# Splitting the top-k picking of a gather kernel into blocks between groups of dots, over two heads

**Profiler page.** One profiled execution on the slowest core, in us unless ns is written; L12 is line 12 of the kernel. 1 busy time (PEld: TensorE's weight loads), 2 busy tenths in 40 slices (PEclk: granted clock), 3 DMA queues, 4 the chain that ended last, 5 costly groups with the idle time before them and its releaser, 6 DMA issues.

```text
span 4039.8 us, 37582 instructions
## 1 busy us (share of the span) xinstructions
PE 3307.8 (82%) x8088; PEld 1560.1 (39%) x8088; DVE 2284.5 (57%) x5112; ACT 1154.3 (29%) x3148; POOL 1218.9 (30%) x1180
## 2 busy tenths in 40 slices
PE   6999999999887787777787777778778777777786
PEld 2444444444433333333333333333333333333332
DVE  4435540003666666656666666666666666666664
ACT  3036540000122332322232223223222323232232
POOL 1000000002344343333433344334334334444342
PEclk8999999999989898998988898889889888999888
DMA  7301011113799999989998999899989989999997
GB/s 267 117 37 38 17 39 52 37 44 125 293 369 381 361 377 364 358 349 356 378 361 351 363 379 367 343 357 377 362 343 367 370 345 360 382 361 383 354 370 300
DMA packets 173709, 1166.98 MB, mean 289 GB/s; under 512 B 23079, under 2 KB 23207, under 8 KB 40782
## 3 DMA queue, kind: packets, MB, share of 16 engines
q0 software_dynamic: 147456, 1073.81, 67.3%
q1 hardware_dynamic: 26190, 92.52, 6.2%
HBM read 1157.83 MB, written 8.42 MB: 289 GB/s over the span
## 4 chain that ended last, share of the span: by engine, by line
PE 46%; DMA 27%; DVE 12%; issue 7%; ACT 3%; POOL 2%; DVEq 1%; ACTq 1%; POOLq 0%; SPq 0%
DMA xs<-in_uv,idx_stage 25%; PE bank L1291 21%; PE bank L1107 17%; DVE lru L1003 6%; PE bank L1239 3%; DMA lru<-in_uv,idx_stage 1%; POOL xs L491 1%; PE bank L1176 1%; PE bank L1261 1%; ACT diag L673 1%; ACT wrow L667 1%; PE bank L1081 1%; ACTq L669 1%; DVE cand_rep L987 1%; DVE cand_rep L984 1%
## 5 line engine op out<-in xcount | busy, mean ns | idle before, releaser
L1291 PE MATMUL bank<-lru,diag 128*128 128x512 f32 x2048 | 1125.7, 712 | 538.2 <-ACT diag L673 538.2
L1291 PE MATMUL bank<-xs,diag 128*128 128x512 f32 x2048 | 910.2, 597 | 82.5 <-ACT diag L673 81.8
L491 POOL DMA_INDIRECT lru<-in_uv,idx_stage x512 | 564.9, 1103 | 1312.0 <-PE bank L1291 1224.3
L1003 DVE SCALAR_TENSOR_TENSOR lru<-lru,wgt 128x1024 bf16<-128x1024 f32 x512 | 617.8, 1224 | 605.2 <-DMA lru<-in_uv,idx_stage 567.8
L1291 PEld LDWEIGHTS bank<-lru,diag 128*128 128x128 f32 x2048 | 459.9, 231 | 1136.9 <-ACT diag L673 575.9
L1003 DVE SCALAR_TENSOR_TENSOR lru<-xs,wgt 128x1024 bf16<-128x1024 f32 x512 | 620.3, 1225 | 271.1 <-DMA xs<-in_uv,idx_stage 258.1
L491 POOL DMA_INDIRECT xs<-in_uv,idx_stage x512 | 562.9, 1099 | 489.7 <-PE bank L1291 396.9
L1291 PEld LDWEIGHTS bank<-xs,diag 128*128 128x128 f32 x2048 | 378.7, 190 | 572.5 <-issue 428.6
L664 ACT ACTIVATE gact<-dots 128x4 f32<-128x4 f32 x256 | 52.6, 205 | 1847.7 <-DVE lru L1003 1847.7
L1107 PE MATMUL bank<-hT,wgt 128*128 128x512 f32 (+1 forms) x1280 | 530.7, 575 | 10.8 <-ACT lru L630 4.9
L673 ACT ACTIVATE diag<-consts,wrow 128x128 f32<-128x128 f32 x1024 | 332.7, 390 | 97.0 <-PE bank L1291 61.4
(11 more groups left out here) (202 smaller groups left out, 2437.7 us busy)
## 6 DMA issues: line engine op xcount, KB each, us to landing
ybT<-in_w_mod SPq DMA_DIRECT2D x10, 2048.0 KB, 7.8
wgt<-in_w_in SPq DMA_DIRECT2D x36, 512.0 KB, 4.1
lru<-in_uv,idx_stage POOLq DMA_INDIRECT x512, 7.9
xs<-in_uv,idx_stage POOLq DMA_INDIRECT x512, 10.1
hT<-in_wq SPq DMA_DIRECT2D x10, 512.0 KB, 8.6
hT<-in_w_mod SPq DMA_DIRECT2D x2, 2048.0 KB, 18.1
xs<-in_x SPq DMA_DIRECT2D x2, 2048.0 KB, 13.3
wgt<-in_wl SPq DMA_DIRECT2D x8, 512.0 KB, 6.3
```

Source lines behind the costliest of these rows:

```text
L491: pool.indirect_dma_start(out=ring[k % RING], out_offset=None, in_=t_in["uv"], in_offset=bass.IndirectOffsetOnAxis(ap=idx_stage[:, k:k + 1 ...
L1003: last = STT(dot_junk[:, k % 2, :], ring[k % RING][:, 0:D], 1.0, h2_cur, ALU.mult, ALU.mult, accum_out=dots[:, k:k + 1])
L1291: last = mm(bank[c][:, :], diag[:, k % BATCH, :], ring[k % RING][:, D + c * H:D + (c + 1) * H], start=False, stop=False, skip_group_check= ...
```

**Starting point.**

| | before |
|---|---|
| time, median of three | 4046.83 us |
| span of the profiled execution | 4039.8 us |
| PE busy | 3307.8 us (82%) |
| DVE busy | 2284.5 us (57%) |
| ACT busy | 1154.3 us (29%) |
| POOL busy | 1218.9 us (30%) |
| DMA queue of the gathers | 1073.81 MB, 67.3% of 16 engines' span |
| chain that ended last | PE 46%, DMA 27%, DVE 12%, issue 7%, ACT 3% |
| dots (L1003), both halves of the ring | 1024 of them, 1238.1 us busy |

**Task.**

```python
def peer_block(xb, wq, keys, u_tab, v_tab):
    T = xb.shape[0]
    q = (xb @ wq).reshape(T, PEER_HEADS, 2, PEER_HALF_DIM).astype(jnp.float32)
    s = jnp.einsum('thpd,hpkd->thpk', q, keys.astype(jnp.float32))
    sv, si = lax.top_k(s, PEER_TOPK)                      # 16 of 128 keys, twice
    cand = (sv[:, :, 0, :, None] + sv[:, :, 1, None, :]).reshape(T, PEER_HEADS, PEER_TOPK * PEER_TOPK)
    cidx = (si[:, :, 0, :, None] * N_KEYS + si[:, :, 1, None, :]).reshape(T, PEER_HEADS, PEER_TOPK * PEER_TOPK)
    top_s, pos = lax.top_k(cand, PEER_TOPK)               # 16 of 256 pairs
    eidx = jnp.take_along_axis(cidx, pos, axis=-1)
    g = jax.nn.softmax(top_s, axis=-1)
    u = jnp.take(u_tab, eidx, axis=0)
    act = jax.nn.gelu(jnp.einsum('thkd,td->thk', u, xb).astype(jnp.float32))
    v = jnp.take(v_tab, eidx, axis=0)
    return jnp.einsum('thk,thkd->td', (g * act).astype(xb.dtype), v)
```

**Change tried.**

`pick_keys` takes one of the two key halves per call, and `pick_experts` is cut in two: `rank_experts` (the 256 sums, their top 16, the maximum for the softmax) and `name_experts` (the indices and the gates). The four blocks stand after the four groups of dots. Keys are still picked two heads ahead; ranking and naming are now done one head ahead, in the head after the one that picked the keys. ScalarE's exponential (`soft_exp`) moves from the end of head j, for head j + 2, to the place after its first `weigh`, for head j + 1. The last two heads of the last tile are written out.

```diff
-            def head(j, front):
+            def head(j, front, more=True):      # ScalarE
                 f = j + AHEAD
                 weigh(j, 0)
+                if more:
+                    soft_exp(j + 1)
                 if front:
                     copy_q(f)
                 weigh(j, 1)
@@
                 weigh(j, 2)
                 weigh(j, 3)
-                if front:
-                    soft_exp(f)
@@
-            def pick_keys(f):
-
-                dve.wait_ge(score_done, f + 1)
-                nc.vector.tensor_copy(s_sb[:, :, :].rearrange("p a n -> p (a n)"), bank[6][:, 0:2 * NK])\
-                    .then_inc(score_copied, 1)
-                dve.drain()
-                for p in range(2):
-                    top16(s_sb[:, p, :], s_rep[:, :], key_val[:, p, :], key_idx[:, p, :])
-                dve.drain()
-
-            def pick_experts(f):
+            def pick_keys(f, p):
+
+                if p == 0:
+                    dve.wait_ge(score_done, f + 1)
+                    nc.vector.tensor_copy(s_sb[:, :, :].rearrange("p a n -> p (a n)"), bank[6][:, 0:2 * NK])\
+                        .then_inc(score_copied, 1)
+                    dve.drain()
+                top16(s_sb[:, p, :], s_rep[:, :], key_val[:, p, :], key_idx[:, p, :])
+                dve.drain()
+
+            def rank_experts(f):
...
                 TS(soft[:, 0:1], top_val[:, 0:1], -1.0, None, ALU.mult).then_inc(max_ready, 1)
                 dve.drain()
+
+            def name_experts(f):
...
-            def head(j, front):
-                for b in range(NB - 1):
-                    dot_batch(j, b)
+            def head(j, front, more=True):      # VectorE
+                dot_batch(j, 0)
+                if more:
+                    rank_experts(j + 1)
+                dot_batch(j, 1)
+                if more:
+                    name_experts(j + 1)
+                dot_batch(j, 2)
                 if front:
-                    pick_keys(j + AHEAD)
-                dot_batch(j, NB - 1)
+                    pick_keys(j + AHEAD, 0)
+                dot_batch(j, 3)
                 if front:
-                    pick_experts(j + AHEAD)
+                    pick_keys(j + AHEAD, 1)
@@
             for f in range(AHEAD):
-                pick_keys(f)
-                pick_experts(f)
+                for p in range(2):
+                    pick_keys(f, p)
+                if f == 0:
+                    rank_experts(f)
+                    name_experts(f)
                 residual(NT // 2 + 1 + f)
```

More of the change, by code:

```diff
@@ L711, in tile_body @@
                     copy_h2T(i + 1)
-                with act.Fori(PH - AHEAD, PH) as h:
-                    head(i * PH + h, not last)
+                    with act.Fori(PH - AHEAD, PH) as h:
+                        head(i * PH + h, True)
+                else:
+                    head(i * PH + PH - 2, False)
+                    head(i * PH + PH - 1, False, False)
             square_front(0)
@@ L719, in _ @@
                 copy_qT(f)
-            for f in range(AHEAD):
-                soft_exp(f)
+            soft_exp(0)
             tile_body(0, True, False)
@@ L1047, in tile_body @@
                     front_norm(i + 1)
-                with dve.Fori(PH - AHEAD, PH) as h:
-                    head(i * PH + h, not last)
+                    with dve.Fori(PH - AHEAD, PH) as h:
+                        head(i * PH + h, True)
+                else:
+                    head(i * PH + PH - 2, False)
+                    head(i * PH + PH - 1, False, False)
             residual(0)
```

**Estimate beforehand.** It took the 64 heads to be bound by the gathers and their ring of eight slots (DMA busy 0.92). Crediting 64 x 1.4 = 90 us, it predicted 3955 us, 8 times in 10 between 3870 and 4040.

**After the run.** The kernel now needs 2.2% less time.

The kernel after takes 3953.95 us (median of four runs, 3945.01 to 3969.72) against 4045.28 us before in the same comparison: a ratio of 0.9775, with a 95% interval of 0.9752 to 0.9797, or 91 us less. The forecast was 3955 us. The time is as forecast; the place from which it comes is not.

A forecast was written before the change was run, and what follows sets the result against it.

The forecast's parts named there:

- I credit 1.4 us a head, 64 x 1.4 = 90 us: Over the 64 heads' gathers: the saving credited per head, 90 us in all, the rest left to slot loop and tile steps.
- Lateness of 2 us: First group of the next head: its dots, held behind the picking of experts, estimated to end about 2 us late.
- The hole of 1.4 us: After the late group: DMA share of 0.50 for 2.8 us, a hole of 1.4 us, most of which should go.
- the cap of 237 us: Over the 64 heads: filling every hole in DMA time would save at most 0.08 x 2960 = 237 us.
- The steps between tiles: Between tiles: named with the slot's loop as where the rest, beyond the credited 90 us, was left; no size of their own.
- The slow side: TensorE: gaps before four evenly spaced groups, more lower-clock starts, 8.83 us for 7.1 a head, half hidden; about 4100 us.

**Why the prediction was right or wrong.**

**The measured outcome and its cause.** The change made the kernel 91 us faster (3953.95 against 4045.28 us, ratio 0.9775). The cause: VectorE's block of about 7.5 us that picks experts stood at the end of every head, and at three places of a tile something else of VectorE's stood right behind it: the finish of the last tile, the norm of the next, and, at the start of tiles 2 to 6, an idle time of about 6 us with a copy of 0.7 us. Together they kept VectorE from its dots for 12 to 16 us, and the ring of eight slots ran short: at such a head 0 no gather was issued for 14.89 us, the DMA share fell to 0.83 (0.88 in a head 2), and these heads took 48 to 52 us against 44.6. Moving the block away cut those gaps to 9 to 11 us. The 23 heads behind a step gave 94.0 us, 90.7 of them in the 19 whose gap had been over 12 us; the other 40 gave nothing (0.1 us more), by the two traces. Shown by runs: 6 us of scratch work put back in front of those steps alone brought the kernel to 4055.47 us (99.8 us in the same 19 heads, 3.8 in the other four), while the block left whole in every head, but two groups behind the steps, cost only about 10 us (3963.76 us). Two ends are open. How much of the loss was TensorE at a lower granted clock behind such a gap (0.87 against 0.96 in a head 0) no run separates. And in the kernel before, with the block carried behind the first group after each step, 3986.09 us were measured, not the 3945 to 3975 forecast from this cause alone. There the whole block makes the second group late instead, and 27 us came out of ordinary heads for a reason not found.

**The time and the direction** (3955 us, faster with a chance of 0.74) were met, but by a sum whose main step was wrong.

**The step that failed: "I credit 1.4 us a head, 64 x 1.4 = 90 us".** It took a saving that is the same in each head. Measured, it is 0.0 us in the 40 ordinary heads (1785.5 and 1785.6 us in sum), and 5.2, 4.8 and 2.4 us in the heads behind a copy, a finish and a norm (36.3 / 7, 38.4 / 8, 19.3 / 8). That 23 x 4.1 comes near 64 x 1.4 is chance. The prediction had a bound that spoke against its own term: it read 45.8 us a head where nothing is picked, against a mean of 46.3, which leaves 0.5 us a head, or about 30 us.

**Lateness of 2 us, read rightly, priced wrongly.** The first group of a head was indeed late before: in ordinary heads its first dot started 9.5 us after the last dot of the head before, and its four dots ran back to back; after, it starts 3.8 us behind that dot. But lateness of a group is paid only where it lets the DMA engines run out of work. In three ordinary heads they were busy 0.96 of the time before at 379 GB/s, and 0.97 after at 380. With all picking left out, an ordinary head still took 44.4 us; with half the bytes it took about 34.4 us. The bytes of the gathers set it.

**The hole of 1.4 us** (a DMA share of 0.50 over 2.8 us), which the prediction expected to vanish in each head, was one stretch of one head. It was not checked against a whole head, whose share of 0.96 left little to gain. The share of 0.92 over the whole phase, and the cap of 237 us from it, mixed ordinary heads with those behind a step.

**"The steps between tiles" were set aside** as what the change does not reach. They were where it acted. The timeline of before shows it: behind the block at a tile's start VectorE stood idle for 6.1 us more, then copied 0.69 us, and then ran eight dots back to back, where an ordinary head has a backlog of four or five.

**What held.** No work is removed, and the block's length was right. The picks were in time: GpSimd's waits of 1432.7 us before its gathers in the kernel after end with TensorE freeing a slot, and its waits for the picks come to 0.2 us. ScalarE's exponential is hidden, although its table loads for the gelu rose from 64 to 107 and its busy time from 1154.3 to 1204.9 us. The Trainium skill, ScalarE: Activation LUTs, section "What ACT_TABLE_LOAD costs", gives 1283 ns for a load; the trace agrees, with a mean of 1283 ns.

**The slow side** (TensorE starts more groups at the lower clock, 4100 us) did not come. The granted clock over the phase rose from 0.90 to 0.93 of full, and the matmuls of the weighted rows took 2000.3 us against 2035.9. It rose most where the long idle times went away: from 0.87 to 0.96 in a head 0, from 0.92 to 0.94 in three ordinary heads.

**What to carry to other kernels.**

A ring of buffers absorbs work on an engine off its path up to a limit, here a gap of about 10 us between two groups of dots, and beyond it each microsecond costs about one. The limit is no property of the ring alone: with half the bytes, a gap of 9.2 us already cost a head about 3 us, where it had cost 0.6. So look for the places where two pieces of side work meet, or one meets an idle time, not for the longest piece: sort the repeats of a loop by what stands between them before averaging over them, and compare the bound engine's share in each kind. Where a repeat already runs at that engine's rate, smoothing brings nothing, however late its groups look; where a long block must stay, put it away from both sides of such a step.

**What the runs showed of the hardware.**

At the start of tiles 2 to 6, where the engines go back to the start of the loop over tiles, VectorE stood idle for 5 to 7 us before the copy of the tokens, with nothing that released it ("issue"). The timeline after:

```profile
2129.49 0.28 DVE L957 FIND_INDEX8 key_idx<-key_val,s_rep 128x8 uint32<-128x128 f32 x1
2136.87 0.69 DVE L1044 COPY wgt<-wgt 128x1024 f32<-128x1024 f32 x1 [7.09 <-issue]
2137.95 1.30 DVE L1007 SCALAR_TENSOR_TENSOR lru<-lru,wgt 128x1024 bf16<-128x1024 f32 x1 [0.38 <-issue]
```

It is there in the kernel before too (6.13 us ahead of 2172.96), and with scratch work ahead of the copy it stood ahead of that work (5.78 us). Ahead of tiles 1 and 7, which are reached without going back, it is missing; before, at tile 7:

```profile
3661.91 0.23 DVE L996 TENSOR_SCALAR lru<-top_exp,soft 128x16 f32 x1 [0.17 <-issue]
3662.54 0.69 DVE L1035 COPY wgt<-wgt 128x1024 f32<-128x1024 f32 x1 [0.40 <-issue]
```

So it belongs to the way back to the start of the loop. With the picking left out, which makes the body of the loop shorter (2860 instructions on VectorE in all against 5112), the idle time at the same five places was only 0.7 us. Its cause was not tried. It is the largest part of that step's gap, and the gap behind it is just short enough to be absorbed now.

Random rows of 8 KB, 1 MB to a gather, came at 375 GB/s over the whole phase and at 430 GB/s in stretches of 2.8 us (one from 2257.80 us on; its DMA share of 1.04 says that so short a stretch is counted some per cent too high). The Trainium skill, DMA: Bandwidth & Descriptors, section "Where 436 GB/s comes from", puts the ceiling of the fabric at 435 GB/s, with which that stretch agrees; it also says that for transfers between HBM and SBUF a limit of about 358 GB/s a core binds, and there the measurement differs: with this one core at work, 372 to 392 GB/s held over whole heads.
